# Bias rows stored from ScalarE's queue, values from GpSimd's, keys one stage later, and half of the merge weights loaded within HGRN

### What is the reference?

```python
def decoder_layer(x, p, S0, attn_fn, ...):
    h = rmsnorm(x, g_mix)
    aq, ak, av, iq, ik, iw, hq, hf, hi, hg, za, zb = jnp.split(h @ w_in, offs, axis=-1)
    att = attn_fn(q, k, v, qi, ik, wi)             # index top-k, bias rel_bias[bucket(distance)]
    hgo, S = hgrn2_branch(hq, hf, hi, hg, lb, g_hgrn, S0)
    mix = jax.nn.sigmoid(za) * (att @ w_branch_a) + jax.nn.sigmoid(zb) * (hgo @ w_branch_b)
    x = x + mix @ w_out
    x = x + peer(rmsnorm(x, g_ffn), ...)
    x = x + jax.nn.sigmoid(rmsnorm(x, g_ple) @ w_ple_gate) * (p @ w_ple_proj)
    return x, k, v, ik, S                          # k, v, ik and S are outputs too
```

### Which lines change?

The bias rows go from ScalarE's queue, after the norm's squares; the values from GpSimd's; the keys and index keys from SyncE in the index stage. In HGRN the state comes as samples 0 and 1, then the rest, and half of `w_ab` (2 MB) follows the first four value rows, into space of `proj` that is free by then; the merge loads only the other half. Two scratch areas of the merge move.

```diff
 # project_first
-            sp.wait_ge(s_bc, 1)
-            sp.dma_start(skew[:, :, 0:SK - 1],
-                         rev[:, REV - SK + 1:REV].unsqueeze(1).to_broadcast([NH, P, SK - 1])).then_inc(s_sk, 16)
             for n in range(NTL, NTL + RING):
 ...
-            sp.wait_ge(s_ct, 2 * TT)
-            sp.dma_start(O["v_p"].rearrange("(t p) n -> p t n", p=P), vtok[:, 0:NT, :]).then_inc(s_o, 16)
-            sp.dma_start(O["v_s"], vtok[0:TS, NT, :]).then_inc(s_o, 16)
-            sp.wait_ge(s_cp, NTL)
-            sp.dma_start(O["kT"], proj[:, AK, :]).then_inc(s_o, 16)
-            sp.wait_ge(s_ikc, 2)
-            sp.dma_start(O["ikT"], ikT[0:HD, :]).then_inc(s_o, 16)
+        @block.gpsimd
+        def _(pool):
+            pool.wait_ge(s_ct, 2 * TT)
+            pool.dma_start(O["v_p"].rearrange("(t p) n -> p t n", p=P), vtok[:, 0:NT, :]).then_inc(s_ov, 16)
+            pool.dma_start(O["v_s"], vtok[0:TS, NT, :]).then_inc(s_ov, 16)
 ...
             norm.squares(act)
+            act.wait_ge(s_bc, 1)
+            act.dma_start(skew[:, :, 0:SK - 1],
+                          rev[:, REV - SK + 1:REV].unsqueeze(1).to_broadcast([NH, P, SK - 1])).then_inc(s_sk, 16)
 # index_keys
             for n in range(more, tiles.count):
                 tiles.load(sp, n)
+            sp.dma_start(O["kT"], proj[:, AK, :]).then_inc(s_o, 16)
+            sp.dma_start(O["ikT"], ikT[0:HD, :]).then_inc(s_o, 16)
 ...
-            sp.wait_ge(s_o, 64)
+            sp.wait_ge(s_o, 32)
+            sp.wait_ge(s_ov, 32)
+def early_ab(proj):
+    flat = proj[:, :, :].rearrange("p m n -> p (m n)")
+    free = flat[:, HQ * N:HQ * N + 2 * DC * P].rearrange("p (m c n) -> p m c n", m=2, c=DC)
+    return free, proj[:, HF:HF + 4, 0:TP]
+def load_ab(sp, I, part, i, s_ab):
+    sp.dma_start(part, I["w_ab"][2 * i:2 * i + 2].rearrange("t p c n -> p t c n")).then_inc(s_ab[i], 16)
 # hgrn, GpSimd
-                        pool.wait_ge(s_d, 16)
+                        pool.wait_ge(s_d[0], 16)
                     else:
+                        if b == 2:
+                            pool.wait_ge(s_d[1], 16)
 # hgrn, SyncE
-                sp.dma_start(ss[:, :, :, :], I["state"]).then_inc(s_d, 16)
+                sp.dma_start(ss[:, 0:2], I["state"][:, 0:2]).then_inc(s_d[0], 16)
 ...
+                    if b == VR - 1:
+                        sp.dma_start(ss[:, 2:TS], I["state"][:, 2:TS]).then_inc(s_d[1], 16)
+                        sp.wait_ge(s_qm, 1)
+                        load_ab(sp, I, early_ab(proj)[0], 0, s_ab)
+                        for m in range(2):
+                            sp.dma_start(early_ab(proj)[1][:, 2 * m:2 * m + 2, :],
+                                         I["w_ab"][2 + m].rearrange("p (r c) n -> p r (c n)", r=2)).then_inc(s_ab[1], 16)
 # merge_tail, SyncE
-            for i in range(4):
-                sp.dma_start(ab[:, 2 * i:2 * i + 2], I["w_ab"][2 * i:2 * i + 2].rearrange("t p c n -> p t c n")
-                             ).then_inc(s_ab[i], 16)
+            for i in range(2, 4):
+                load_ab(sp, I, ab_of[i], i, s_ab)
 # merge_tail, TensorE
-                    pe.wait_ge(s_ab[m // 2], 16)
+                    pe.wait_ge(s_ab[m // 2], 32 if m == 2 else 16)
```

More of the change, by code:

```diff
@@ L219, in _, with project_first @@
             dve.wait_ge(s_c2, 1)
-def project_first(nc, I, O, c, h, proj, ikT, vtok, hitok, iwtok, rev, skew, work, s_sk, s_o):
+def project_first(nc, I, O, c, h, proj, ikT, vtok, hitok, iwtok, rev, skew, work, s_sk, s_ov):
     RING = 4
@@ L393, in load_bias, with index_keys @@
         sp.dma_start(toep[:, k::NH // 2, :], part).then_inc(s_i[k], 16)
-def index_keys(nc, I, c, h, proj, ikT, iwtok, maskp, maskS, work, toep, skew, s_i, s_sk, s_o):
+def index_keys(nc, I, O, c, h, proj, ikT, iwtok, maskp, maskS, work, toep, skew, s_i, s_sk, s_o, s_ov):
     R = TS * NH
@@ L976, in chunks, with hgrn @@
     return t[:, h, 0:TP].rearrange("p (c k) -> p c k", k=CH)
-def hgrn(nc, I, O, c, dec, proj, hitok, hgoT, spare, v_dram, spent):
+def early_ab(proj):
[4 more added lines that the diff above has]
+    sp.dma_start(part, I["w_ab"][2 * i:2 * i + 2].rearrange("t p c n -> p t c n")).then_inc(s_ab[i], 16)
+def hgrn(nc, I, O, c, dec, proj, hitok, hgoT, spare, v_dram, s_ab, spent):
     RS = 2 * (P // CH) + 1
@@ L999, in hgrn @@
         pT = a.ps("hg_ps_t", [P, 1, 512])
-        s_d, s_o = a.sem("hg_loaded"), a.sem("hg_stored")
+        s_d, s_o = [a.sem(f"hg_states_loaded{i}") for i in range(2)], a.sem("hg_stored")
         s_x, s_xc, s_s, s_sc, s_u, s_st, s_oo, s_oc = (a.sem("hg_" + x) for x in (
@@ L1391, in merge_tail, with ab @@
         a = Alloc(nc, ctx)
-        ab = M.S_all[:, 0:DC * DC * P].rearrange("p (m c n) -> p m c n", m=DC, c=DC)
+        late = mixed(M.S_all[:, 0:4 * DC * P], 2, 2 * DC * P)
+        soon, rows = early_ab(proj)
+        ab_of = [soon, rows] + [late[:, i].rearrange("p (m c n) -> p m c n", m=2, c=DC) for i in range(2)]
+        s_ab = M.s_ab
+        def ab(m, k):
+            if m // 2 == 1:
+                return rows[:, m % 2 * 2 + k // 4, k % 4 * P:(k % 4 + 1) * P]
+            return ab_of[m // 2][:, m % 2, k, :]
         mix, tb = M.mix, a.sb("mg_b", [P, 2, TD])
         ps = a.ps("mg_ps", [P, DC, 512])
-        s_ab = [a.sem(f"mg_weights_loaded{i}") for i in range(4)]
         s_p, s_q, s_ga, s_gb, s_m = (a.sem("mg_" + k) for k in (
@@ L1439, in _ @@
                     for k in range(4):
-                        last = nc.tensor.matmul(ps[:, 2 * (m % 2) + j, 0:HALF], ab[:, m, k, :],
+                        last = nc.tensor.matmul(ps[:, 2 * (m % 2) + j, 0:HALF], ab(m, k),
                                                 attT[:, k, j * HALF:(j + 1) * HALF], start=(k == 0), stop=(k == 3))
@@ L1448, in hgrn_product @@
                 for k in range(4):
-                    last = nc.tensor.matmul(ps[:, 4 + m % 4, 0:c1 - c0], ab[:, m, 4 + k, :], hgoT[:, k, c0:c1],
+                    last = nc.tensor.matmul(ps[:, 4 + m % 4, 0:c1 - c0], ab(m, 4 + k), hgoT[:, k, c0:c1],
                                             start=(k == 0), stop=(k == 3))
@@ L2411, in build @@
                     maskS = d.sb("maskS", [TS, L])
-                    s_sk, s_o = a.sem("bias_rows_stored"), a.sem("kv_stored")
+                    s_sk, s_o, s_ov = a.sem("bias_rows_stored"), a.sem("keys_stored"), a.sem("values_stored")
                     s_i = [a.sem(f"at_bias_loaded{k}") for k in range(NH // 2)]
-                    project_first(nc, I, O, c, h, proj, ikT, vtok, hitok, iwtok, rev, scratch["rev"], work, s_sk, s_o)
+                    project_first(nc, I, O, c, h, proj, ikT, vtok, hitok, iwtok, rev, scratch["rev"], work, s_sk, s_ov)
                     c.slots.stage_ends(HQ)
@@ L2418, in build @@
                         maskp, toep = e_pro.sb("maskp", [P, NT, TP]), e_pro.sb("toep", [P, NH, TP])
-                        spent = index_keys(nc, I, c, h, proj, ikT, iwtok, maskp, maskS, work, toep, scratch["rev"], s_i,
-                                           s_sk, s_o)
+                        spent = index_keys(nc, I, O, c, h, proj, ikT, iwtok, maskp, maskS, work, toep, scratch["rev"], s_i,
+                                           s_sk, s_o, s_ov)
                         c.slots.stage_ends(ZA - HQ)
@@ L2425, in build @@
                 spare = (vtok[:, 0:4, :].rearrange("p t n -> p (t n)"), ikT[:, 0:TP], proj[:, AK, 0:TP], c.reset[:, :])
-                spent = hgrn(nc, I, O, c, dec, proj, hitok, hgoT, spare, scratch["v"], spent)
+                s_ab = [a.sem(f"mg_weights_loaded{i}") for i in range(4)]
+                spent = hgrn(nc, I, O, c, dec, proj, hitok, hgoT, spare, scratch["v"], s_ab, spent)
             M = Tiles()
@@ L2444, in build @@
                 M.low = proj[:, 0:ZA, :].rearrange("p m n -> p (m n)")
-                qA, qhA, q8, qB, qhB, M.rtA, M.rtB, M.small = views(M.low, (2048, 1024, 128, 4096, 1024, N - TD, TD, 2048))
+                qA, qhA, q8, M.rtA, qhB, qB, M.rtB, M.small = views(M.low, (2048, 1024, 128, N - TD, 1024, 4096, TD, 2048))
                 M.qA, M.qB = mixed(qA, 2 * PH, P), mixed(qB, 2 * PH, 2 * P)
@@ L2448, in build @@
                 M.q8 = q8.rearrange("p (a h b) -> p a h b", a=2, h=PH)
-                M.sqA, M.sqB = mixed(qB[:, 0:DC * (N - TD)], DC, N - TD), mixed(qB[:, 0:DC * TD], DC, TD)
+                sqA = M.S_all[:, 4 * DC * P:4 * DC * P + DC * (N - TD)]
+                M.sqA, M.sqB, M.s_ab = mixed(sqA, DC, N - TD), mixed(qB[:, 0:DC * TD], DC, TD), s_ab
                 spent = merge_tail(nc, I, c, proj, attT, hgoT, dec, x, h, M, spent)
```

### What does the profiler show before the change?

One profiled execution on the slowest core, in us unless ns is written; L12 is line 12 of the kernel. 1 busy time (PEld: TensorE's weight loads), 2 busy tenths in 40 slices (PEclk: granted clock), 3 DMA queues, 4 the chain that ended last, 5 costly groups with the idle time before them and its releaser, 6 DMA issues. The chain is left out here.

```text
span 2185.0 us, 24740 instructions
## 1 busy us (share of the span) xinstructions
PE 2029.0 (93%) x8843; PEld 1514.4 (69%) x8843; DVE 1303.4 (60%) x2799; ACT 362.9 (17%) x781; POOL 586.5 (27%) x547
## 2 busy tenths in 40 slices
PE   6977999976879999999999999999699999999997
PEld 4755578762768867677777777776477777777786
DVE  2004487764522297799999899996644546445233
ACT  1001147642200202211122222221000000000011
POOL 0001100013500000432345555553533334343000
PEclk9987999987999999999999999999899999999998
DMA  3152211114333423778799999999999999999611
GB/s 134 39 78 70 107 68 49 49 31 122 110 133 105 147 96 116 268 287 307 269 353 387 396 414 390 404 402 408 399 360 354 357 386 378 390 355 351 224 51 64
DMA packets 167888, 513.81 MB, mean 235 GB/s; under 512 B 18405, under 2 KB 52845, under 8 KB 164182
## 3 DMA queue, kind: packets, MB, share of 16 engines
q1 hardware_dynamic: 94806, 275.72, 34.9%
q0 software_dynamic: 60288, 213.96, 25.8%
q10 hardware_dynamic: 12672, 22.55, 2.7%
HBM read 462.42 MB, written 49.74 MB: 234 GB/s over the span
## 5 line engine op out<-in xcount | busy, mean ns | idle before, releaser
L1993 PE MATMUL ex_ps<-proj,ring 128*128 128x320 f32 x2048 | 558.1, 436 | 20.9 <-DMA ring<-in_v 20.9
L1938 PE MATMUL ex_ps<-h,ring 128*128 128x320 f32 x2048 | 566.0, 434 | 2.3 <-PEq L1556 2.3
L1993 PEld LDWEIGHTS ex_ps<-proj,ring 128*128 128x128 f32 x2048 | 393.0, 192 | 185.7 <-DMA ring<-in_v 22.1
L1938 PEld LDWEIGHTS ex_ps<-h,ring 128*128 128x128 f32 x2048 | 384.5, 191 | 152.6 <-issue 3.8
L2169 DVE TENSOR_TENSOR proj<-proj 128x320 f32<-128x320 f32 x124 | 53.0, 490 | 254.3 <-DMA proj<-scratch_a 234.4
L2103 DVE SCALAR_TENSOR_TENSOR gx_sum<-proj,gx_sum 128x1024 f32<-128x1024 f32 x120 | 154.2, 1285 | 8.8 <-DVE gx_sum L2103 0.5
L2085 DVE CUSTOM_DVE_ANT_0 proj<-proj,gx_tokens 128x1024 f32<-128x1024 f32 x120 | 143.8, 1222 | 2.1 <-DMA proj<-in_u,at_last 1.8
L1846 POOL DMA_INDIRECT proj<-in_v,at_last x76 | 105.7, 1391 | 84.4 <-DVE gx_sum L2103 68.5
L1840 POOL DMA_INDIRECT proj<-in_u,at_last x76 | 88.2, 1160 | 141.2 <-DVE proj L2085 128.7
L2030 ACT ACTIVATE proj<-proj 128x2 f32<-128x2 f32 x100 | 20.5, 205 | 614.4 <-DVE proj L2085 612.9
L378 PE MATMUL gate_ps<-h,work 128*128 128x260 f32 x512 | 117.6, 383 | 0.0
(11 more groups left out here) (389 smaller groups left out, 2625.6 us busy)
## 6 DMA issues: line engine op xcount, KB each, us to landing
ring<-in_uT SPq DMA_DIRECT2D x128, 512.0 KB, 6.6
ring<-in_v SPq DMA_DIRECT2D x128, 512.0 KB, 6.8
scratch_a<-ex_gelu ACTq DMA_DIRECT2D x64, 320.0 KB, 7.1
scratch_w<-proj SPq DMA_DIRECT2D x10, 2048.0 KB, 12.2
proj<-scratch_a SPq DMA_DIRECT2D x15, 1280.0 KB, 9.5
proj<-scratch_w SPq DMA_DIRECT2D x15, 1280.0 KB, 11.4
work<-in_w_t SPq DMA_DIRECT2D x37, 512.0 KB, 3.5
ring<-in_w_q SPq DMA_DIRECT2D x32, 512.0 KB, 3.4
```

The costliest lines, as they stand in the source:

```text
L1938: last = nc.tensor.matmul(y[:, bank(n), 0:TD], u[:, n % UR, k, :], xn[:, k, 0:TD], start=(k == 0), stop=(k == DC - 1))
L1993: last = nc.tensor.matmul(y[:, m, 0:TD], ring[:, (E1 + e) % UR, m * P:(m + 1) * P], hidden_of(part_of[e])[:, e - parts[part_of[e]][0], :], ...
```

### How long did it take before?

| what | us |
|---|---|
| time, median of 3 runs (lowest, highest) | 2187.62 (2187.19, 2190.71) |
| the profiled execution's own time, its span | 2186.62, 2185.0 |
| TensorE matmul busy, share of the span | 2029.0, 93% |
| bias rows (2556 KB) issued by SyncE, at | 113.53 |
| 16 matmuls of 128x260 in the index stage, first and second group | 5.34, 3.77 |
| samples' state (2048 KB) issued in HGRN, at | 560.75 |
| value rows (256 KB each) issued behind it, first at | 561.84 |
| merge weights' issue begins, at | 609.43 |

### What did the forecast say?

The prediction took the engine arriving last at two boundaries, the first stage's end and HGRN's end, to bound the kernel. Its terms, 16.2 + 4.9 + 1.5 + 2.7 + 6.5 = 31.8 us saved, gave 2156 us, between 2149 and 2167.

### Faster or slower?

Change in run time: -1.5%.

The changed kernel takes 2157.45 us (median of 4 runs, 2154.04 to 2157.75), against 2187.4 us for the kernel before in the same comparison: 29.95 us less by the medians. The measured ratio is 0.9849, with a 95% interval of 0.9836 to 0.9861; by it the kernel is 33.0 us faster, 30.4 to 35.9, a little more than by the medians.

A forecast was written before the change was run, and what follows sets the result against it.

The forecast's parts named there:

- The stage would begin near 150.3 us, 16.2 us earlier.: First stage's end: next stage begins half a microsecond after VectorE's last copy, near 150.3 us instead of 166.5; 16.2 us.
- The weight tile behind the bias rows would be there, 4.9 us.: Start of the next stage: the tile TensorE waited 4.88 us for should already have landed; 4.9 us saved.
- The first group would run at the full clock, 1.5 us.: First projection group: after a short gap, runs in about 3.8 us like the second, instead of 5.34; 1.5 us.
- TensorE would set the end of HGRN, 2.7 us.: HGRN: GpSimd's samples begin 4 to 5 us earlier; TensorE then sets the end near 602.0 us, not 604.66; 2.7 us.
- The merge's wait would go, 6.5 us.: Merge's start: the 7.30 us wait for weights shrinks to the stage's switch, under 1 us; 6.5 us.
- Nothing behind would give time back.: Rest of the kernel: nothing behind the improved places should give the saved time back.
- two hold-ups that could have made the kernel slower: Weights delay GpSimd's samples in HGRN, bias rows delay the first stage: over 31.8 us together, some 2192 us; slower, chance 0.02.
- five places of the forecast: Stage start 16.2 us, weight tile 4.9, first projection group 1.5, HGRN's end 2.7, merge's wait 6.5; sum 31.8 us.

### Why was the prediction right, but not in every step?

The forecast was 2156 us, 2149 to 2167; measured were 2157.45 us, 29.95 us less than before by the medians (33.0 by the ratio, 30.4 to 35.9), where the sum of terms gave 31.8.

The main cause of the gain is the order in SyncE's queue: the store of the skewed bias rows stood ahead of weight tiles and output stores that the next stage needed. With this store alone moved, the kernel took 2167.82 us against 2189.29, about two thirds of the whole gain. The skewed bias rows are 2.6 MB, read from 8 partitions, and the profile shows how slowly they move. In the kernel before, while they and little else were under way:

```profile
127.00:134.00 7.00, 7.00 (x33) 6.08 (x32) 0.00 (x0) 0.60 (x1) 0.00 (x0) 1.00 0.47 51
```

and in the kernel after, on ScalarE's queue:

```profile
50.00:60.00 10.00, 10.00 (x39) 6.95 (x38) 1.03 (x4) 0.00 (x0) 0.00 (x0) 1.00 0.47 51
```

(window, length, busy time of TensorE, weight loads, VectorE, ScalarE and GpSimd, granted clock, share of the DMA engines, GB/s). In both places the store moves 51 GB/s with under half of the engines' time, so it needs an estimated 2.62 MB / 51 GB/s = 51 us. Issued at 113.53 us, it held up what followed until about 165 us, past the stage's arithmetic, which ended at 149.79; the last output store was issued at 164.58 us. After the change it is issued at 27.11 us:

```profile
27.11 1.29 ACTq L333 DMA_DIRECT2D scratch_rev<-rev  x1
```

By the same estimate it is over at about 78 us, before SyncE asks for its next weight tiles at 85.41 us. The change altered the queue and the hour together, and which of them is needed was not tried.

- *The stage would begin near 150.3 us, 16.2 us earlier.* It began at 150.38, 16.10 us earlier. SyncE's issuing had been last at the stage's end, as the forecast said. With the bias rows moved alone the stage began at 150.62 us; with the stores moved alone and the bias rows left, it began early too, but the kernel took 2193.14 us against 2189.29. The visible wait stood at the stores; the cause was ahead of them.
- *The weight tile behind the bias rows would be there, 4.9 us.* It was: 5.47 us from the stage's start to its first projection group, as the scores ahead of it ran faster too. With the stores moved alone TensorE waited 23.71 us for this tile, whose issue behind the bias rows ended at 148.63 us and which was in use only from 174.87. The Trainium skill, "DMA: Bandwidth & Descriptors", section on queues, rings and completion order, says that "on each SDMA engine descriptors are consumed in ring order"; by that rule a tile issued behind a slow store on one queue waits for it, and this wait agrees.
- *The first group would run at the full clock, 1.5 us.* It did with the whole change (3.77 us, 1.57 saved from group to group), but with the bias rows moved alone it took 5.46 us, after a gap of 2.73 us where the whole change leaves 1.78. Whether the longer gap or the execution made this was not tried, so the term is not shown to be the change's to keep.
- *TensorE would set the end of HGRN, 2.7 us.* This step failed. GpSimd set it: its chain of samples takes 33.1 us from the first value row in the kernel before, with the whole change, and with the changes in HGRN alone, with or without the split of the state. It began 6.32 us after the stage began instead of 10.06, 3.74 us sooner where the forecast had 4 to 5, and HGRN became 3.75 us shorter. TensorE still waited 2.37 us for the last sample. The forecast had TensorE too late. It gave each of eight groups of sample matmuls the 1.1 us of the kernel before, but TensorE ran those at a granted clock of 0.81; after the change seven groups took 6.28 us, 0.90 each, at 1.00 (first before, then after):

```profile
593.20:599.80 6.60, 6.59 (x52) 4.76 (x47) 1.03 (x3) 1.77 (x9) 6.23 (x6) 0.81 0.20 81
...
571.50:577.70 6.20, 6.20 (x64) 4.94 (x55) 1.63 (x4) 1.77 (x9) 5.76 (x7) 1.00 0.21 86
```

TensorE was also free for the samples 30.84 us after the stage began, where the kernel before needed 32.78. With the weights loaded early but the state in one load, samples began 9.68 us in, and HGRN stayed at 49.6 us.
- *The merge's wait would go, 6.5 us.* Saved were 6.47 us.
- *Nothing behind would give time back.* The profile of the whole change loses 3.22 us between the index stage's second projection group and the samples' attention; about half of it at a granted clock of 0.78 instead of 1.00 where the attention begins. A kernel with the same instructions up to HGRN as the kernel before lost 3.5 us there too (304.11 against 300.62 us), so this looks like a spread between executions and is not shown to be the change's. The two hold-ups that could have made the kernel slower did not come: with the bias rows beside the first weights the first stage's arithmetic ended at 150.10 us instead of 149.79, and with the merge weights ahead of the later value rows GpSimd's chain kept its 33.1 us.

At the five places of the forecast the profiles show 16.10 + 5.47 + 1.57 + 3.75 + 6.47 = 33.4 us won, 1.6 more than its sum, and some 4 us lost elsewhere, which leaves the 29.2 us between the two spans. That the time came within 1.5 us of the forecast is therefore in part luck: terms too small and a loss that was not forecast partly cancel.

The parts add up within the noise: by the ratios, the bias rows alone gave 21.7 us and the changes in HGRN and the merge alone 9.6, together 31.3, against 33.0 (30.4 to 35.9) for the whole change.

### What carries over to other kernels?

When a stage ends on the issuing of small stores, look at what was issued before them on the same queue: a large store as slow as this one (51 GB/s) should be issued as early as its data are there, on a queue that has nothing urgent behind it. Moving the victims instead of the cause only moves the wait to the next transfer in line (23.71 us for a weight tile here). Where two engines meet at a stage's end, work out both arrival times from their own chains, and before you take over an engine's pace from a stretch, look at the granted clock there (1.1 us a group at 0.81, 0.90 at 1.00).

### What did the runs show of the hardware?

The store of the bias rows, eight partitions wide, kept the DMA engines 0.47 busy and moved 51 GB/s, the same with the other queues silent (50 to 60 us, after) as with a weight tile queued behind it (127 to 134 us, before). The Trainium skill, "DMA: Bandwidth & Descriptors", section on why a DMA increments its semaphore by 16, has a copy split over the largest number of engines, at most 16, that divides the slowest dimensions of both sides; with 8 there, that is half of the engines, and the share of 0.47 agrees.

A slow store holds up the issuing itself: behind it SyncE took 4.59, 7.69 and 4.54 us to issue stores of 256, 4 and 260 KB, and 0.37 to 0.43 us each with the slow store issued earlier on ScalarE's queue.

A group of sixteen equal matmuls after a gap of 2.2 us, where the attention begins, ran in 3.77 us in one execution (granted clock 1.00) and in 5.46 us in another (0.78), with the same instructions around it. Profiles of two kernels that differ by 3 us in one stretch need a third before a cause is named.
